# Two-layer hybrid diffusion backbone: depthwise convolution, token loading, modulation and the second layer's adaLN moved between engines

### Which function is being tuned?

```python
def rglru_coeffs(x, wa, ba, wx, bx, lam):
    r = jax.nn.sigmoid(block_diag(x, wa, ba))
    i = jax.nn.sigmoid(block_diag(x, wx, bx))
    log_a = -LRU_C * r * jax.nn.softplus(-lam)
    return jnp.exp(log_a), jnp.sqrt(-jnp.expm1(2.0 * log_a)) * (i * x)

def conformer_branch(v, dw_w, dw_b, ln_g, ln_b):
    g = v[..., :D_CONV] * jax.nn.sigmoid(v[..., D_CONV:])
    g = dwconv(g, dw_w, dw_b, CONF_CONV_PAD)          # 31 taps, one filter per channel
    return jax.nn.silu(layernorm(g, ln_g, ln_b))
...
    x = x + sincos_2d(rows, GRID_W, D_MODEL)
    for l in range(DEPTH):
        m_x = jax.nn.silu(c) @ w_mod[l] + b_mod[l]
        m_c = jax.nn.silu(c_ctx) @ w_mod[l] + b_mod[l]
        h_x = modulate(rmsnorm(x, norm1_g[l]), sh1x, sc1x)     # h * (1 + scale) + shift
        h_c = modulate(rmsnorm(xc, norm1_g[l]), sh1c, sc1c)
        o_c, o_x = mixer(h_c, h_x, not last, ...)   # w_in; RG-LRU scans + conformer_branch; w_out
        x = x + g1x * o_x
        f_x = modulate(rmsnorm(x, norm2_g[l]), sh2x, sc2x)
        ...
        y = swiglu(h, ...) if l % 2 == 0 else moe_swiglu(h, ...)   # dense, then top 2 of 8 experts
        x = x + g2x * y
    return rmsnorm(x, final_g)
```

### Which lines change?

- The convolution runs on PE alone. GpSimd's DMA queue writes a pair of gated chunks to DRAM and reads each back as `g4`: in each group of 32 channels, four copies of the rows shifted by 0 to 3 tokens fill the 128 partitions. DVE builds, per chunk, the 128x32 matrices that hold four taps each (`td`); eight of them per group, in four column tiles of 32, make 31 taps (the 32nd is zero). DVE adds the bias (`conv_out`).
- Tokens, context and position table are the first loads of the sync queue, in front of the modulation weights, and are transposed and summed first. Half of the position table is loaded in one row of 64 and repeated. The parameter rows come through GpSimd's queue.
- Scale and shift of three norms run on ACT (`modulate`); the low part of activations goes from GpSimd to DVE (`low`), but for the FFN's.
- The second layer's modulation units run on PE like the first's, four 128x32 tiles; the DVE sums are gone. Their ring slot is freed by PE instead of DVE.

```diff
-POOL_CHUNK, DVE_CHUNKS, PE_CHUNKS = 0, ((0, 1, 2), (0, 1)), ((3,), (2, 3))
-DIAGS = 4
-DVE_ITEMS = (5, 10)
-PE_TAPS = (3, 8)
-PE_FROM = (5, 4)
+QUADS, GROUPS, GC = 8, 4, 32
+CONV_AFTER = ({2: 0, 3: 1, 5: 2, 6: 3}, {3: 0, 4: 1, 6: 2, 7: 3})
...
+    def taps_of(l, c_):
+
+        return par[:, 2 * l + 1, :].rearrange("p (g q c) -> p q g c", g=GROUPS, c=KL)[:, :, :, c_]
...
+            inc(sp.dma_start(K[:, 0:K_IOTA], consts[:, 0:K_IOTA]), "consts_in", 16)
+            inc(sp.dma_start(K[:, K_IOTA:K_W - CAP], consts[:, K_IOTA8:K_W]), "consts_in", 16)
+            for t in range(2):
+                inc(sp.dma_start(xrow[:, t, :], ctx[0, t * P:(t + 1) * P, :]), "x_in", 16)
+                inc(sp.dma_start(xrow[:, 2 + t, :], tokens_in[0, t * P:(t + 1) * P, :]), "x_in", 16)
+            pos_rows = pos_t.rearrange("(k p) n -> p k n", p=P)
+            inc(sp.dma_start(pos[:, 0:KD // 2, :], pos_rows[:, 0:KD // 2, :]), "pos_in", 16)
+            inc(sp.dma_start(pos[:, KD // 2:KD, 0:GRID], pos_rows[:, KD // 2:KD, 0:GRID]), "pos_in", 16)
...
-                if u >= KD + RING and UNITS[u - RING][:2] == ("ad", 0):
+                if u >= KD + RING and UNITS[u - RING][0] == "ad":
                     sp.wait_ge(sem["mm_done"], MM[UNITS[u - RING]])
                 elif u >= KD + RING:
-                    sp.wait_ge(sem["lo_done"], LO[u - RING])
-                nk, n_ = unit_k(kind, a), D if (kind, a) == ("ad", 0) else UC
+                    sp.wait_ge(sem["lo_done"], HI[u - RING])
...
-            def conv(l):
-
-                c_ = POOL_CHUNK
-                v_ = pv[:, 0:C if l == 0 else C // 2]
-                pool.wait_ge(sem["hL_done"], counts["low"])
-                pool.wait_ge(sem["glu_done"], KL * l + c_ + 1)
-                pool.wait_ge(sem["pad_zero"], 4 * (l + 1))
-                for t in range(TAPS):
-                    done = l * (2 * TAPS - 1) + 2 * t
-                    g_, o_ = conv_part(l, c_, t, pool=True)
-                    if t == 0:
-                        inc(nc.gpsimd.tensor_scalar(o_, g_, tap(l, t, c_), layer_par(l, R_DWB + c_), ALU.mult, ALU.add), "pool_conv")
-                    else:
-                        pool.wait_ge(sem["pool_conv"], done - 1)
-                        inc(nc.gpsimd.tensor_tensor(v_, g_, tap(l, t, c_).to_broadcast([P, C if l == 0 else C // 2]), ALU.mult), "pool_conv")
-                        pool.wait_ge(sem["pool_conv"], done)
-                        inc(nc.gpsimd.tensor_tensor(o_, o_, v_, ALU.add), "pool_conv")
...
+            def shift_copies(l, pair):
+
+                some = slice(0, 2) if l == 0 else slice(1, 2)
+                n0 = 0 if l == 0 else GW
+                for h in range(2):
+                    c_ = 2 * pair + h
+                    pool.wait_ge(sem["glu_done"], KL * l + c_ + 1)
+                    pool.wait_ge(sem["pad_zero"], 4 * (l + 1))
+                    inc(pool.dma_start(gs[l, c_, :, n0:2 * GW].rearrange("p (s n) -> p s n", n=GW), glu[:, h, some, :]), "glu_out", 16)
+                pool.wait_ge(sem["glu_out"], 32 * (2 * l + pair + 1))
+                for h in range(2):
+                    c_ = 2 * pair + h
+                    if KL * l + c_:
+                        pool.wait_ge(sem["pe_conv"], KL * l + c_)
+                    for j in range(GROUPS):
+                        src = gs[l, c_, :, :].rearrange("(g c) n -> c g n", c=GC)[:, :, n0 + j:2 * GW]
+                        inc(pool.dma_start(g4[GC * j:GC * j + GC, :, n0:2 * GW - j], src), "taps_in", 16)
...
+            def modulate(l, which):
+
+                sh = 0 if which == 1 else 3 * KD
+                act.wait_ge(sem["amp_done"], AMP[(l, which)])
+                for k in range(KD):
+                    m_ = cnt["h32"]
+                    act.wait_ge(sem["scaled"], cnt["scaled"] + 1)
+                    if m_ >= 2:
+                        act.wait_ge(sem["hL_done"], m_ - 1)
+                    for v_, half in ((1, slice(0, C)), (0, slice(C, T))):
+                        ins = nc.scalar.activation(h32[:, m_ % 2, half], norm_t[:, (0, 1, 3)[k % 3], half], ACT.Identity,
+                                                   scale=amp[:, k, v_:v_ + 1], bias=mt[l][:, sh + k, v_:v_ + 1])
+                        inc(ins, "h32_done" if v_ == 0 else "ctx_done")
+                    cnt["scaled"] += 1
+                    round_h(hH[:, k, :], slice(0, T))
...
+            def low(dst, n_sel):
+
+                m_ = state["low"]
+                dve.wait_ge(sem["hH_done"], m_ + 1)
+                hi_ = hH[:, dst, n_sel].bitcast(F32)
+                inc(V.tensor_tensor(hL[:, dst, n_sel], h32[:, m_ % 2, n_sel], hi_, ALU.subtract), "hL_done")
+                state["low"] += 1
+
+            def norm(l, which):
 
                 def scaled(k):
 
-                    src = xT[:, :, k, :] if full == 0 else xT[:, 1, k, :]
-                    r_ = rstd[:, 0:n].rearrange("p (s n) -> p s n", s=2) if full == 0 else rstd[:, 0:n]
-                    t_ = buffer(k)[:, 0:n].rearrange("p (s n) -> p s n", s=2) if full == 0 else buffer(k)[:, 0:n]
+                    two = norm_t[:, (0, 1, 3)[k % 3], :].rearrange("p (s n) -> p s n", s=2)
+                    inc(V.tensor_tensor(two, xT[:, :, k, :], rstd[:, :].rearrange("p (s n) -> p s n", s=2), ALU.mult), "scaled")
+
+                if (l, which) == (0, 1):
+                    inverse_root(l, which, 0)
+                    scaled(0)
+                    scaled(1)
+                    amplitudes(l, which)
+                else:
+                    amplitudes(l, which)
+                    inverse_root(l, which, 0)
+                    scaled(0)
+                    scaled(1)
+                for k in range(KD):
+                    if k + 2 < KD:
+                        scaled(k + 2)
+                    low(k, slice(0, T))
+                state["h32"] += KD
...
-            def conv(l, a, b):
-
-                for m_ in range(a, min(b, len(DVE_CONV[l]))):
-                    t, c_ = DVE_CONV[l][m_]
-                    base = DVE_BASE[l]
-                    if t == 0:
-                        dve.wait_ge(sem["glu_done"], KL * l + c_ + 1)
-                    g_, o_ = conv_part(l, c_, t)
-                    if t == 0:
-                        inc(V.tensor_scalar(o_, g_, tap(l, t, c_), layer_par(l, R_DWB + c_), ALU.mult, ALU.add), "conv_step")
-                    else:
-                        dve.wait_ge(sem["conv_step"], base + m_)
...
+            def tap_diags(l, c_):
+
+                if KL * l + c_ >= 2:
+                    dve.wait_ge(sem["pe_conv"], KL * l + c_ - 1)
+                shape = [P, QUADS, GROUPS, GC]
+                inc(V.tensor_tensor(td[:, c_ % 2, :, :, :], mask32[:, :].unsqueeze(1).unsqueeze(1).to_broadcast(shape),
+                                    taps_of(l, c_).unsqueeze(3).to_broadcast(shape), ALU.mult), "td_done")
+
+            def conv_out(l, c_):
+
+                dve.wait_ge(sem["pe_conv"], KL * l + c_ + 1)
+                b_ = bank[B_CONV]
+                if l == 0:
+                    o_, b_ = cv[:, c_, :, :], b_[:, :].rearrange("p (s n) -> p s n", s=2)
+                else:
+                    o_, b_ = cv[:, c_, 1, :], b_[:, 0:C]
+                inc(V.tensor_scalar(o_, b_, layer_par(l, R_DWB + c_), None, ALU.add), "pe_conv_out")
...
+                    if tile % 2 == 0:
+                        inc(nc.tensor.transpose(bank[n][:, 0:rows_], prow[0:rows_, tile, :], ident[0:rows_, 0:rows_]), "params_t")
+                        continue
+                    taps = K[0:TAPS * KL, K_ID:K_ID + P].rearrange("p (q j c) -> p j q c", j=GROUPS, c=KL)
+                    for g in range(GROUPS):
+                        for j in range(GROUPS):
+                            last = mm(bank[n][GC * j:GC * j + GC, GC * g:GC * g + GC], prow[0:TAPS * KL, tile, GC * g:GC * g + GC],
+                                      taps[:, j, :, :], start=True, stop=True)
+                    inc(last, "params_t")
...
-            def conv(l, a, b):
-
-                full = side(l, "x")
-                for m_ in range(a, b):
-                    t, c_ = PE_CONV[l][m_]
-                    if t == 0:
-                        pe.wait_ge(sem["glu_done"], KL * l + c_ + 1)
-                    pe.wait_ge(sem["diag_done"], PE_BASE[l] + m_ + 1)
-                    b_ = bank[pe_bank(c_)]
-                    dst = b_[:, :].rearrange("p (s n) -> p s n", s=2) if full == 0 else b_[:, 0:C]
-                    src = glu[:, c_, :, t:t + C] if full == 0 else glu[:, c_, 1, t:t + C]
-                    inc(mm(dst, diag[:, m_ % DIAGS, :], src, start=(t == 0), stop=(t == TAPS - 1)), "pe_conv")
+            def conv(l, c_):
+
+                m_ = KL * l + c_
+                pe.wait_ge(sem["td_done"], m_ + 1)
+                pe.wait_ge(sem["taps_in"], 64 * (m_ + 1))
+                if m_:
+                    pe.wait_ge(sem["pe_conv_out"], m_)
+                for q in range(QUADS):
+                    for g in range(GROUPS):
```

(168 more changed lines are left out.)

187 lines of the change are left out of this document (62 added, 125 removed).

### What did one profiled run look like?

One profiled execution on the slowest core, in us unless ns is written; L12 is line 12 of the kernel. 1 busy time (PEld: TensorE's weight loads), 2 busy tenths in 40 slices (PEclk: granted clock), 3 DMA queues, 4 the chain that ended last, 5 costly groups with the idle time before them and its releaser, 6 DMA issues.

```text
span 1840.0 us, 21606 instructions
## 1 busy us (share of the span) xinstructions
PE 1654.1 (90%) x7803; PEld 1327.2 (72%) x7803; DVE 1354.2 (74%) x1409; ACT 991.2 (54%) x875; POOL 251.8 (14%) x317
## 2 busy tenths in 40 slices
PE   3777978799999999787759999999999999999993
PEld 2455546588788886655758888888888888888882
DVE  1688964755546666678349888888888889898985
ACT  0413743222122123358237777878787878787873
POOL 1292231210010010565220000000000000000000
PEclk8889988899999999789869999999999999999997
DMA  9344452463445555120069999999999999999995
GB/s 317 118 138 137 137 160 69 130 213 126 149 138 177 189 172 161 57 73 20 0 263 371 375 386 365 396 370 400 362 398 360 406 355 402 357 408 349 406 364 192
DMA packets 194836, 458.47 MB, mean 249 GB/s; under 512 B 9184, under 2 KB 101344, under 8 KB 194784
## 3 DMA queue, kind: packets, MB, share of 16 engines
q1 hardware_dynamic: 191456, 449.37, 66.9%
q0 software_dynamic: 1664, 5.24, 0.8%
q10 hardware_dynamic: 1664, 3.16, 0.6%
HBM read 441.49 MB, written 16.25 MB: 249 GB/s over the span
## 4 chain that ended last, share of the span: by engine, by line
issue 49%; PE 33%; DVE 8%; POOL 4%; ACT 3%; DMA 2%; ACTq 0%; POOLq 0%; DVEq 0%
PE bank L1401 26%; PE bank L1427 2%; DVE conv_out L1038 2%; DMA pos_t<-in_pos_t 2%; PE bank L1391 2%; DVE h L1023 1%; POOL tap_diags L565 1%; POOL pool_product L554 1%; POOL conv_out L556 1%; PE bank L1414 1%; DVE w_lo L929 1%; DVE rstd L989 1%; PE bank L1494 1%; DVE rec_conv L1054 1%; PE bank L1503 1%
## 5 line engine op out<-in xcount | busy, mean ns | idle before, releaser
L607 ACT ACTIVATE w_hi<-raw 128x2048 fp32r<-128x2048 f32 (+1 forms) x375 | 680.7, 1829 | 290.3 <-PE bank L1636 92.5
L1267 DVE TENSOR_TENSOR w_lo<-raw,w_hi 128x2048 fp32r<-128x2048 f32 (+1 forms) x317 | 678.9, 2168 | 98.8 <-ACT w_hi L607 98.7
L1401 PE MATMUL bank<-h_hi,w_hi 128*128 128x512 f32 (+1 forms) x736 | 293.1, 398 | 79.0 <-POOL h_lo L533 42.5
L1401 PE MATMUL bank<-h_hi,w_lo 128*128 128x512 f32 (+1 forms) x736 | 280.4, 381 | 0.0
L1401 PE MATMUL bank<-h_lo,w_hi 128*128 128x512 f32 (+1 forms) x736 | 279.7, 380 | 0.0
L1636 PE MATMUL bank<-w_hi,xe_hi 128*128 128x512 f32 x864 | 255.1, 377 | 1.5 <-DVE xe_lo L1299 1.5
L1636 PE MATMUL bank<-w_hi,xe_lo 128*128 128x512 f32 x864 | 252.6, 374 | 0.0
L1636 PE MATMUL bank<-w_lo,xe_hi 128*128 128x512 f32 x864 | 251.9, 373 | 0.0
L1401 PEld LDWEIGHTS bank<-h_hi,w_hi 128*128 128x128 f32 x736 | 146.8, 199 | 116.1 <-issue 40.1
L929 DVE TENSOR_TENSOR w_lo<-raw,w_hi 128x2048 fp32r<-128x2048 f32 (+1 forms) x58 | 132.0, 2283 | 64.8 <-ACT w_hi L607 64.8
L1636 PEld LDWEIGHTS bank<-w_hi,xe_lo 128*128 128x128 f32 x864 | 152.5, 188 | 29.1
(11 more groups left out here) (205 smaller groups left out, 1813.9 us busy)
## 6 DMA issues: line engine op xcount, KB each, us to landing
raw<-in_moe_w SPq DMA_DIRECT2D x250, 1024.0 KB, 7.4
raw<-in_moe_w SPq DMA_DIRECT2D x72, 768.0 KB, 5.4
raw<-in_w_mod SPq DMA_DIRECT2D x40, 1024.0 KB, 6.0
raw<-in_ffn_w SPq DMA_DIRECT2D x30, 1024.0 KB, 5.4
raw<-in_w_in SPq DMA_DIRECT2D x16, 1024.0 KB, 5.6
first_mod<-in_w_mod SPq DMA_DIRECT2D x8, 1024.0 KB, 23.7
raw<-in_w_out SPq DMA_DIRECT2D x8, 1024.0 KB, 5.1
x_by_slot<-zeros SPq DMA_DIRECT2D x12, 512.0 KB, 7.2
```

What stands on the lines that cost most here:

```text
L607: return nc.scalar.activation(dst, src, ACT.Copy, scale=scale)
L1267: inc(V.tensor_tensor(wl[s][:, 0:n], raw[i % NR][:, 0:n], wh[s][:, 0:n].bitcast(F32), ALU.subtract), "e_lo")
L1401: last = mm(dst, l_[:, w_], r_[:, k, sel], start=(n == 0), stop=(n == 3 * k_n - 1))
```

### How fast was the old version?

| | |
|---|---|
| time, median of 3 | 1842.82 us (1842.77 to 1844.13) |
| the profiled execution, its span | 1840.0 us |
| busy share of PE, DVE, ACT, GpSimd | 90%, 74%, 54%, 14% |
| chain that ended last | issue 49%, PE 33%, DVE 8%, POOL 4%, ACT 3%, DMA 2% |

### Faster or slower?

The kernel now needs 1.7% less time.

The kernel takes 1811.67 us (median of 4 runs, 1811.53 to 1814.07) against 1842.99 us (4 runs) before, a ratio of 0.983 (95% interval 0.9815 to 0.9849): 31 us or 1.7% faster, less than half of the forecast 66 us and outside its range. The profiled execution has a span of 1809.7 us against 1840.0.

The account below looks back on a forecast made before the run. The kernel was taken to wait on different things up to 935 us, with PE binding the first mixer after the change; 20 + 15 + 7 + 5 - 8 + 5 + 22 = 66 us gave 1777 us, range 1755 to 1800.

Parts of the forecast that it names:

- The opening: Start of the kernel up to the first products: tokens loaded first would bring the first product some 20 us earlier.
- the two norms: Second norm, behind the first mixer, and third norm, behind the dense FFN: each was to give 5 us.
- the DVE and GpSimd taps held both mixers back: First mixer paced by DVE, busy 113 of 126 us; second mixer's PE behind GpSimd's taps and diagonals.
- the price of the new convolution on PE: Both mixers: about 8 us a chunk, 4 us in layer two, in all 48 us.
- The first mixer: First mixer stage, 92 to 218 us: without DVE's taps PE binds and walks it about 15 us faster.
- its tail: End of the first mixer: no longer waiting for taps, it was to give 7 us more.
- PE's own convolution hardly grows: Convolution on PE, both layers: 48 us in all with the change against 46 us before.
- the norm waits only for the last modulation weights: Opening: transposes, sums and root done under the modulation weights, the basis of the 20 us gain.
- The FFN: Dense FFN, PE-bound: 24 modulation units plus transposes replace cheap one-column products, 8 us lost.
- The second mixer: Second mixer, PE busy 90 of 114 us behind GpSimd's taps and diagonals: 22 us gained.
- The named danger: DRAM copies hold PE some 10 us at each of eight chunks: about 1855 us; slower had chance 0.03.
- The MoE: MoE stage, half the span: expected to stay as it was.

### Why was the prediction wrong: right in direction, the larger gains about half, one loss double?

The main cause of the measured 31 us is the convolution's move off DVE and GpSimd: with it alone put back the kernel took 1838.5 us instead of 1811.7, 27 us more, about 10 to 12 us in each mixer. Against it stands the second layer's adaLN (its modulation products) on PE, which costs 13 us (1798.6 us with it alone put back on DVE). The opening is 11.7 us shorter in the trace and the two norms behind it 3.8 and 3.6 us; no run put the opening or the norms alone back, so these shares are read from the traces and not shown by themselves.

- That the DVE and GpSimd taps held both mixers back was right, and so was the price of the new convolution on PE. A chunk took 7.0 us in the first layer and 3.6 in the second, against 8 and 4 forecast. The Trainium skill, page TensorEngine Tiling (Array Packing), section Tiling Modes, says that column tiles of 128x32 are four and that different tiles load weights and multiply in parallel. The trace agrees: 32 products of 32 columns fit in 7.0 us, 0.87 us for four, where one full product of the old convolution took 0.86 (three in 2.58).
- The first mixer was to give 15 us and its tail 7; they gave 8.2 and 4.0. The failed step is the claim that PE's own convolution hardly grows. In the stretch from the first unit's end to the last unit's it grew from 17.0 to 28.3 us: all four chunks stand there now, where a part of one chunk stood. The freed DVE did its part, as PE's idle time there fell from 28.4 to 8.9 us, but PE's busy time rose from 124.6 to 135.9, and the stretch could only fall from 153.0 to 144.8. The forecast compared 48 us with 46 over both layers. Those 46 us stop at 860 us, while the old products go on to 881: they are 64.1 us in all, 31.7 and 32.4 by layer, and the new ones 43.7, 28.3 and 15.4. So over the whole kernel the convolution's time on PE shrank, and in the stretch that PE binds it grew. Doing the new products twice lengthened the stage by 24.9 of the 28 us added. The tail's smaller gain was not taken apart by a run; in both traces its chain first goes for 14.6 us over ACT's recurrence for the last chunk and a modulation row (232.4 to 247.0 us before, 212.4 to 227.0 after), which the change left as it was.
- The opening was to be 20 us earlier and was 11.7. The failed step was the claim that the norm waits only for the last modulation weights. In program order the split of the first input-projection unit, landed at 41.7 us, stood ahead of the last modulation row on ACT and the reciprocal on DVE. With it moved behind the second norm piece the trace was 5.1 us earlier up to the last norm, though the whole time fell by only 1.5 us, which its spread does not tell from nothing. Two more things stand in the trace, and no run isolated them. The last modulation unit was used at 38.5 us and not at 35. And the granted clock was 0.50 of full speed (1.2 GHz) from 40 to 58 us and 1.00 (2.4 GHz) from 60 us on. It fell after PE had been busy 1.2 of 4 us (34 to 38 us), waiting for modulation weights, and rose after PE had been busy without a gap from 53.7. The 48 products, without a gap, took 13.9 us there against 11.0 in a stretch at 2.4 GHz. In the kernel before, the clock was at 0.50 in the same place, from 60 to 68 us.
- The FFN was to lose 8 us and lost 14.9 in the trace, 13 in the time. The mechanism was right (a full PE gets more work), the term was mis-sized: 24 units and row turns were busy 28.7 us where the one-column products of before were busy 15.6. A loss of 8 amounts to crediting those with about 20. The same page of the Trainium skill says, in the section Tiling Modes, that changing the mode drains TensorE. The 48 products behind a tiled unit took 11.20 us here and those behind row turns, which are not tiled, 11.11: what shows behind the unit is 0.1 us, some 2 us over the 24.
- The second mixer was to give 22 us and gave 12 by its windows. From the third norm's root to the layer norm, so with some of that norm's gain in it, it took 160.6 us before, 146.1 after, and 157.9 with the convolution alone put back. The failed step: the next limit wasn't looked for. From 805 us on ACT works through three chunks of the recurrence, sigmoid, exponential and square root each with a table load, gelu in between: 14 loads of 1.28 us, 18 us. With gelu as a copy, and five loads fewer, the stage ended 5.7 us earlier; with the convolution's products doubled only 5.8 of 14 us showed. The Trainium skill, page ScalarE activation tables: per-element evaluation and per-set limits, section What a function is on this engine, puts functions of different sets one load of 1283 ns apart, and the trace agrees (1283 ns).
- The named danger, that the copies through DRAM hold PE, did not come: the writes took 6.1 us and the reads 10.0 on the chain beside the weights' stream, but PE waited 1.8 us for them, because the products stand one or more units behind. (A pair of chunks takes two writes and eight reads, ten transfers and not the twelve that the forecast counted.)
- The two norms, forecast at 5 us each, gave 3.8 and 3.6 us by their windows. The MoE, forecast to stay, stayed within 1.6 us.

### What carries over to other kernels?

When a load is moved off the engine that sets a stage's pace, the gain isn't that load: count the receiving engine's busy time in that same stage with the new work in it, and then the next engine's chain with its table loads. Work that is cheap on an idle engine is best left there when the other is full: the adaLN's sums fitted on DVE beside the FFN (219 of 378 us busy), and their move to PE cost 13 us. After reordering loads, look at where the first instruction of the next stage stands in each engine's program.

### What did the runs show that was not expected?

- Four float32 products of 128x32 by 512 columns, in four column tiles, cost 0.87 us, against 0.86 us for one full product: packing was nearly free.
- In the second mixer ACT spent 18 of about 63 us in table loads, and 8 of the 14 loads were for gelu and sigmoid, which neighbouring chunks interleave with the recurrence's other functions.
- Kernels that differ only before the MoE differed by up to 2.3 us in the MoE (911.6 to 913.9 us from the last norm's root), enough to hide nearly half of a 5 us gain of the opening.
